# Differential attention on one core: Q and K of a head made between the softmax steps of the head before

**Trace summary.** How to read it: one execution, slowest core, us unless ns; L and a number is a source line. 1 busy time by engine, 2 the same in 40 slices (tenths; PEclk the granted TensorE clock), 3 DMA queues, 4 the chain that set the end, 5 groups by cost and what they waited for, 6 DMA issues and landing times. The chain is left out here.

```text
span 1862.9 us, 27679 instructions
## 1 busy us (share of the span) xinstructions
PE 1497.4 (80%) x7171; PEld 718.6 (39%) x7172; DVE 902.5 (48%) x1946; ACT 436.0 (23%) x890; POOL 360.1 (19%) x596
## 2 busy tenths in 40 slices
PE   5998897987997777887838998865977778878782
PEld 1334335543443333333314564533433333333331
DVE  1797246654654444545426026534544454544454
ACT  3022232121122222112214104520222222222222
POOL 1011023332122222222100000004322222222211
PEclk7999999898998889998968999987998998999897
DMA  8847755499999999999878200046999999999995
GB/s 340 320 173 272 268 178 227 164 381 384 388 379 381 392 382 382 366 366 386 317 259 326 90 0 23 1 168 247 383 403 398 411 395 379 373 405 392 372 357 189
DMA packets 108518, 559.63 MB, mean 300 GB/s; under 512 B 20720, under 2 KB 22304, under 8 KB 52654
## 3 DMA queue, kind: packets, MB, share of 16 engines
q1 hardware_dynamic: 86838, 515.53, 71.7%
q0 software_dynamic: 19200, 37.90, 6.2%
q10 hardware_dynamic: 2424, 5.53, 0.8%
HBM read 543.57 MB, written 32.10 MB: 309 GB/s over the span
## 5 line engine op out<-in xcount | busy, mean ns | idle before, releaser
L1772 PE MATMUL ps<-W,moe_xT 128*64 128x256 f32 x1984 | 283.7, 432 | 115.4 <-issue 72.3
L1855 DVE STREAM_TRANSPOSE att_qT<-att_v 32x256 f32<-32x256 f32 x616 | 268.1, 435 | 63.8 <-issue 48.4
L1772 PE MATMUL ps<-W,att_qT 128*64 128x256 f32 x1632 | 234.5, 433 | 73.9 <-issue 54.7
L1855 DVE STREAM_TRANSPOSE moe_xT<-moe_xg 32x256 f32<-32x256 f32 x528 | 229.7, 435 | 72.1 <-issue 49.8
L1772 PEld LDWEIGHTS ps<-W,moe_xT 128*64 128x64 f32 x1984 | 146.8, 148 | 252.4 <-issue 199.4
L1772 PEld LDWEIGHTS ps<-W,att_qT 128*64 128x64 f32 x1632 | 121.2, 149 | 186.2 <-issue 143.7
L1873 DVE TENSOR_TENSOR att_tmp<-att_tmp,ps 128x256 f32<-128x256 f32 x64 | 27.0, 421 | 236.7 <-ACT att_tmp L1898 236.5
L1873 DVE TENSOR_TENSOR moe_hf<-moe_sl,ps 128x256 f32<-128x256 f32 x64 | 26.9, 421 | 227.2 <-ACT moe_sl L1898 227.1
L1775 PE MATMUL ps<-W,att_qT 128*128 128x512 f32 x208 | 107.9, 664 | 19.4 <-issue 10.4
L1820 PE MATMUL ps<-W,moe_hfT 128*64 128x512 f32 x496 | 116.9, 592 | 3.0 <-issue 3.0
L1820 PE MATMUL ps<-W,att_pdT 128*64 128x512 f32 x408 | 96.5, 594 | 0.0
(11 more groups left out here) (347 smaller groups left out, 1640.3 us busy)
## 6 DMA issues: line engine op xcount, KB each, us to landing
W<-in_moe_w_gate SPq DMA_DIRECT2D x128, 1024.0 KB, 13.6
W<-in_moe_w_up SPq DMA_DIRECT2D x128, 1024.0 KB, 25.5
W<-in_moe_w_down SPq DMA_DIRECT2D x128, 1024.0 KB, 20.9
W<-in_ada_w SPq DMA_DIRECT2D x48, 1024.0 KB, 6.9
W<-in_da_w_qkv SPq DMA_DIRECT2D x6, 2048.0 KB, 10.4
W<-y_scratch SPq DMA_DIRECT2D x12, 1024.0 KB, 14.9
W<-in_cf_w_in SPq DMA_DIRECT2D x3, 2048.0 KB, 24.7
W<-y_scratch SPq DMA_DIRECT2D x12, 512.0 KB, 5.4
```

Of the source, the lines that this page charges most:

```text
L1772: mm = pe.matmul(up_bank(s)[j * SMALL:(j + 1) * SMALL, :, 0, :], xT[:, s % 2, k, 0:SMALL], up_weights(s, k)[:, :, j, :], start=(k == 0), s ...
L1855: last = dve.transpose(xT[p * BLK:(p + 1) * BLK, s % 2, :, t * BLK:(t + 1) * BLK], xg[t * BLK:(t + 1) * BLK, s, :].rearrange("t (k p) -> t ...
```

**Timings so far.**

| what | value |
|---|---|
| median of 3 runs | 1862.35 us (1858.76 to 1866.22) |
| profiled execution | 1864.64 us, span 1862.9 us |
| mean granted TensorE clock | 0.906 |
| TensorE busy over the span | 1497.4 us, 80% |
| VectorE busy over the span | 902.5 us, 48% |
| ScalarE busy over the span | 436.0 us, 23% |
| the products of Q and K (L1202) | 85.0 us, from 1046.0 us on |

**Reference program.**

```python
cos, sin = axial_rope_tables(n_lat)                       # 256 tokens
...
qx = apply_rope(da_queries(hx, da_w_qkv[j]), cos, sin)    # (1, 256, 8 heads, 2, 64)
kx, vx = da_keys_values(hx, da_w_qkv[j])
kx = apply_rope(kx, cos, sin)
kc, vc = da_keys_values(hc, da_w_qkv[j])
k_all = jnp.concatenate([kc, kx], axis=1)                 # 512 keys
v_all = jnp.concatenate([vc, vx], axis=1)
...
s = jnp.einsum('bqhcd,bkhcd->bchqk', qi, k) * scale
p = jax.nn.softmax(s, axis=-1)
pd = p[:, 0] - lam * p[:, 1]
o = jnp.einsum('bhqk,bkhe->bqhe', pd, v)
...
o = rms_norm(o, subln_g) * (1.0 - lam_init)
y = o.reshape(o.shape[0], o.shape[1], V_W) @ w_out
```

**Patch.** The products of head hd are cut into pieces and stand in TensorE's program between the scores, transposes and values of head hd - 1. Scores now use two pairs of PSUM banks, rotations one bank, and the values share banks 0 and 1 with Q and K. ScalarE's copies and VectorE's rope operations are ordered head by head too. VectorE does the maxima and then the weights of the same step, and after both steps of a head the rope of the next Q. The number of products, copies and vector operations stays the same.

```diff
@@ -1187,34 +1187,26 @@
         def rotate(u):
             hd, is_k = u // 2, u % 2
             pe.wait_ge(raw_out, u + 1)
-            if u >= 2:
-                pe.wait_ge(t2_done, u - 1)
+            if u:
+                pe.wait_ge(t2_done, u)
             src = kT[:, hd, 0:SEQ] if is_k else qT[:, hd, :]
-            pe.matmul(m.ps[:, 2 + u % 2, 0:SEQ], rot[:], src, start=True, stop=True).then_inc(turned, 1)
-
-        for u in range(UNITS):
+            pe.matmul(m.ps[:, 2, 0:SEQ], rot[:], src, start=True, stop=True).then_inc(turned, 1)
+
+        def project(u, ks):
             hd, is_k = u // 2, u % 2
             c, n = 2 * is_k + hd // 4, SEQ * (1 + is_k)
-            pe.wait_ge(w_in[c], 16)
-            if u >= 2:
-                pe.wait_ge(raw_out, u - 1)
-            for k in range(KC):
-                mm = pe.matmul(m.ps[:, u % 2, 0:n], score_weights(m, c)[:, k, (hd % 4) * P:(hd % 4 + 1) * P], m.hT[:, k, 0:n], start=(k == 0), stop=(k == KC - 1))
-            mm.then_inc(raw_done, 1)
-            if u == 0:
-                pe.wait_ge(consts_in, CONSTS)
-            else:
-                rotate(u - 1)
-        rotate(UNITS - 1)
-        pe.wait_ge(v_out, 2 * TT)
-        pe.wait_ge(roped, UNITS)
+            for k in ks:
+                mm = pe.matmul(m.ps[:, is_k, 0:n], score_weights(m, c)[:, k, (hd % 4) * P:(hd % 4 + 1) * P], m.hT[:, k, 0:n], start=(k == 0), stop=(k == KC - 1))
+            if ks[-1] == KC - 1:
+                mm.then_inc(raw_done, 1)
 
         def scores(a):
             hd, qt = a // 2, a % 2
-            if a >= 3:
-                pe.wait_ge(exp_done, 2 * (a - 2))
+            pe.wait_ge(roped, 2 * hd + 2)
+            if a >= 2:
+                pe.wait_ge(exp_done, 2 * (a - 1))
             for c in range(2):
-                mm = pe.matmul(m.ps[:, 2 * (a % 3) + c, :], qT[c * QK:(c + 1) * QK, hd, qt * P:(qt + 1) * P], kT[c * QK:(c + 1) * QK, hd, :], start=True, stop=True)
+                mm = pe.matmul(m.ps[:, 3 + 2 * (a % 2) + c, :], qT[c * QK:(c + 1) * QK, hd, qt * P:(qt + 1) * P], kT[c * QK:(c + 1) * QK, hd, :], start=True, stop=True)
                 mm.then_inc(s_done, 1)
 
         def turn_weights(a):
@@ -1222,26 +1214,61 @@
             if a:
                 pe.wait_ge(pT_out, a)
             for t in range(TT):
-                mm = pe.transpose(m.ps[:, 6, t * P:(t + 1) * P], p0[:, a % 2, t * P:(t + 1) * P], m.ident[:])
+                mm = pe.transpose(m.ps[:, 7, t * P:(t + 1) * P], p0[:, a % 2, t * P:(t + 1) * P], m.ident[:])
             mm.then_inc(pT_done, 1)
 
         def values(a):
+
             hd = a // 2
+            if a == 0:
+                pe.wait_ge(v_out, 2 * TT)
+            pe.wait_ge(raw_out, min(2 * hd + 3 if a % 2 == 0 else 2 * hd + 4, UNITS))
             pe.wait_ge(pT_out, a + 1)
-            if a:
-                pe.wait_ge(o_out, a)
             for t in range(TT):
-                mm = pe.matmul(m.ps[:, 7, 0:P], pdT[:, a % 2, t * P:(t + 1) * P], v[:, t, hd * P:(hd + 1) * P], start=(t == 0), stop=(t == TT - 1))
+                mm = pe.matmul(m.ps[:, a % 2, 0:P], pdT[:, a % 2, t * P:(t + 1) * P], v[:, t, hd * P:(hd + 1) * P], start=(t == 0), stop=(t == TT - 1))
             mm.then_inc(o_done, 1)
 
 
-        for a in range(2 * HEADS + 3):
-            if a < 2 * HEADS:
-                scores(a)
-            if 0 <= a - 2 < 2 * HEADS:
-                turn_weights(a - 2)
-            if a >= 3:
-                values(a - 3)
+        for hd in range(HEADS + 1):
+            a0, a1 = 2 * hd - 2, 2 * hd - 1
+            if hd >= 2:
+                values(a1 - 2)
+            if hd < HEADS:
+                pe.wait_ge(w_in[hd // 4], 16)
+                if hd >= 2:
+
+                    pe.wait_ge(o_out, a0 - 1)
+                elif hd:
+                    pe.wait_ge(raw_out, 1)
+                project(2 * hd, range(0, 4))
+            if hd:
+                rotate(2 * hd - 1)
+            if hd < HEADS:
+                project(2 * hd, range(4, KC))
+            if hd:
+                scores(a0)
+            if hd < HEADS:
+                pe.wait_ge(w_in[2 + hd // 4], 16)
+                if hd >= 2:
+                    pe.wait_ge(o_out, a1 - 1)
+                elif hd:
+                    pe.wait_ge(raw_out, 2)
+                project(2 * hd + 1, range(0, 4))
+            if hd:
+                scores(a1)
+            if hd < HEADS:
+                project(2 * hd + 1, range(4, 6))
+            if hd:
+                turn_weights(a0)
+            if hd < HEADS:
+                project(2 * hd + 1, range(6, KC))
+                if hd == 0:
+                    pe.wait_ge(consts_in, CONSTS)
+                rotate(2 * hd)
+            if hd:
+                values(a0)
+                turn_weights(a1)
+        values(2 * HEADS - 1)
         for qt in range(2):
             pe.wait_ge(o_norm, qt + 1)
             for k in range(KC):
@@ -1257,11 +1284,12 @@
             mm.then_inc(y_done, 1)
 
     def scalar(act):
-        for u in range(UNITS):
+        def raw_copy(u):
             hd, is_k = u // 2, u % 2
             act.wait_ge(raw_done, u + 1)
             dst = kT[:, hd, :] if is_k else qT[:, hd, :]
-            act.activation(dst, m.ps[:, u % 2, 0:SEQ * (1 + is_k)], ACT.Copy).then_inc(raw_out, 1)
+            act.activation(dst, m.ps[:, is_k, 0:SEQ * (1 + is_k)], ACT.Copy).then_inc(raw_out, 1)
+
         act.wait_ge(lam_sum, 2)
         act.activation(le[:], ls[:], ACT.Exp).then_inc(lam_exp, 1)
 
@@ -1270,30 +1298,39 @@
             if a >= 2:
                 act.wait_ge(pT_done, a - 1)
             for c, pc in enumerate((p0, p1)):
-                act.activation(pc[:, a % 2, :], m.ps[:, 2 * (a % 3) + c, :], ACT.Exp, bias=nm[:, a, c:c + 1], scale=scale,
+                act.activation(pc[:, a % 2, :], m.ps[:, 3 + 2 * (a % 2) + c, :], ACT.Exp, bias=nm[:, a, c:c + 1], scale=scale,
                                accum_out=sm[:, a, c:c + 1]).then_inc(exp_done, 1)
 
         def weights_copy(a):
             act.wait_ge(pT_done, a + 1)
             if a >= 2:
                 act.wait_ge(o_done, a - 1)
-            act.activation(pdT[:, a % 2, :], m.ps[:, 6, :], ACT.Copy).then_inc(pT_out, 1)
+            act.activation(pdT[:, a % 2, :], m.ps[:, 7, :], ACT.Copy).then_inc(pT_out, 1)
 
         def output_copy(a):
 
             act.wait_ge(o_done, a + 1)
             if a:
                 act.wait_ge(o_sq, a)
-            act.activation(osq[:], m.ps[:, 7, 0:P], ACT.Square, accum_out=ss8[:, a % 2, a // 2:a // 2 + 1]).then_inc(o_sq, 1)
-            act.activation(o[:, a % 2, (a // 2) * P:(a // 2 + 1) * P], m.ps[:, 7, 0:P], ACT.Copy).then_inc(o_out, 1)
-
-        for a in range(2 * HEADS + 3):
-            if 0 <= a - 2 < 2 * HEADS:
-                weights_copy(a - 2)
-            if a < 2 * HEADS:
-                exps(a)
-            if a >= 3:
-                output_copy(a - 3)
+            act.activation(osq[:], m.ps[:, a % 2, 0:P], ACT.Square, accum_out=ss8[:, a % 2, a // 2:a // 2 + 1]).then_inc(o_sq, 1)
+            act.activation(o[:, a % 2, (a // 2) * P:(a // 2 + 1) * P], m.ps[:, a % 2, 0:P], ACT.Copy).then_inc(o_out, 1)
+
+        for hd in range(HEADS + 1):
+            a0, a1 = 2 * hd - 2, 2 * hd - 1
+            if hd >= 2:
+                output_copy(a1 - 2)
+            if hd < HEADS:
+                raw_copy(2 * hd)
+            if hd:
+                exps(a0)
+                exps(a1)
+                weights_copy(a0)
+            if hd < HEADS:
+                raw_copy(2 * hd + 1)
+            if hd:
+                output_copy(a0)
+                weights_copy(a1)
+        output_copy(2 * HEADS - 1)
         for qt in range(2):
             act.wait_ge(o_sq, 2 * HEADS)
             act.activation(st8[:, qt, :], ss8[:, qt, :], ACT.Sqrt, bias=m.eps[:], scale=1.0 / P).then_inc(o_std, 1)
@@ -1321,22 +1358,23 @@
         dve.wait_ge(lam_step, 3)
         for i in range(2):
             dve.tensor_reduce(ls[:, i:i + 1], lj[:, i * QK:(i + 1) * QK], AX.X, ALU.add).then_inc(lam_sum, 1)
-        for u in range(UNITS):
+        dve.wait_ge(lam_exp, 1)
+        dve.tensor_tensor(nlam[:], le[:, 1:2], le[:, 0:1], ALU.subtract).then_inc(lam_step, 1)
+        dve.wait_ge(lam_step, 4)
+        dve.tensor_scalar(nlam[:], nlam[:], -lam_init, None, ALU.add).then_inc(lam_step, 1)
+        dve.wait_ge(lam_step, 5)
+
+        def rope(u):
             hd, is_k = u // 2, u % 2
             dst = kT[:, hd, 0:SEQ] if is_k else qT[:, hd, :]
             dve.wait_ge(turned, u + 1)
             if u:
                 dve.wait_ge(roped, u)
             dve.tensor_tensor(t1[:], dst, cosT[:], ALU.mult).then_inc(t1_done, 1)
-            dve.tensor_tensor(t2[:], m.ps[:, 2 + u % 2, 0:SEQ], sinT[:], ALU.mult).then_inc(t2_done, 1)
+            dve.tensor_tensor(t2[:], m.ps[:, 2, 0:SEQ], sinT[:], ALU.mult).then_inc(t2_done, 1)
             dve.wait_ge(t1_done, u + 1)
             dve.wait_ge(t2_done, u + 1)
```

(21 more changed lines are left out.)

**Estimate beforehand.** The prediction took TensorE alone to bind the steady heads, with the ends deciding: 11 + 7 x 17.0 + 17 = 147 us for the stage, 2 us more than before, giving 1865 us, range 1856 to 1876.

**After the run.** The kernel needs nearly the same time, 0.29% more.

The changed kernel takes 1866.05 us (median of 20 runs, 1860.75 to 1871.23), the kernel before 1859.89 us (20 runs, 1856.8 to 1866.22). The ratio is 1.0029, 95% interval 1.0020 to 1.0037: about 5.4 us slower (0.0029 x 1859.89). The busy times hardly moved: TensorE 1499.2 us against 1497.4, VectorE 904.7 against 902.5.

A forecast was written before the change was run, and what follows sets the result against it.

The forecast's parts named there:

- the bare products of the first head: Start of the stage: the first head is projection with nothing beside it, 11 us.
- TensorE alone would bind the steady heads: Steady heads: VectorE's softmax steps go under TensorE's projections; 17.0 us a head, against 17.1 before.
- A head would take 17.0 us: Steady head: 11.3 us of projection plus two softmax steps make 15.9 to 16.5 us; with new waits 17.0 us.
- about 0.7 us of waiting for ScalarE's copy: A head's second step: transposes and values follow each other with ScalarE's copy between, about 0.7 us idle.
- would just be hidden under TensorE's work: Steady head: two softmax steps in series, 4.66 us each, 9.3 us together, fit under about 9.7 us of TensorE work.
- The forecast's way to 1875 us: Seven heads: the 0.4 us margin is missed, TensorE waits 1 to 1.5 us more in each.
- The last head would take about 17 us: Last head, steps with nothing beside them: 4 us, 9.3 us of series and 4 us, together about 17 us.
- The part ahead of the first scores: Last head: values, rotation and rope before the softmax series, 4 us.
- the series up to the second transposes: Last head: two softmax steps one after the other, from maxima to transposes, 9.3 us.
- scores, transposes, values and copies: Last head: TensorE's products and the copies, counted beside the series, 4 us.
- The stage would take 147 us: Whole stage: 11 + 7 x 17.0 + 17 = 147 us, 2 us more than before.
- Nothing behind the stage depends on its order: Work after the stage: claimed not to depend on the stage's order; no size given.

**Why the prediction was right on the verdict and short on the size.**

The forecast was 1865 us, within 0.5% of the kernel before; measured were 1866.05 us, a ratio of 1.0029. The time agrees better than the reasoning: the forecast counted 2 us for the change, and the measured difference is 5.4 us (3.7 to 6.9). Part of the agreement is luck, since the three runs of before that were known had a median of 1862.35 us and twenty have 1859.89 us.

**The main cause of the loss is the last head, which the new order leaves alone.** The change interleaves heads 1 to 7 with the products of the next; the softmax steps of head 8 have none beside them. This head takes 18.51 us, with TensorE busy for 9.62 us of it. With the bare products of the first head it comes to 28.8 us, where one head with all filling and draining took 25.3 us before: 3.5 of the 5.8 us that the trace shows as lost up to the next stage. With VectorE taking both row maxima of the last head first, products with unread results in TensorE's waits there, and the values moved behind half of the next Q in the other heads, the kernel measured 0.9984 of the time before instead of 1.0029, and the last head took 14.30 us instead of 18.51.

A second, smaller cause is a new wait of 0.78 us in each head. Together with 0.10 us more work it outweighs the idle time that the change saves, and costs 1.5 us over seven heads. With the values moved behind half of the next Q, and nothing else changed, the kernel measured 1.0001 of the time before; its trace is 3.1 us shorter than that of the changed kernel up to the next stage. The two edits in the last head bring another 4.2 us there. Of the 5.8 us lost, the remaining 0.8 us lie behind the stage, and their cause stays open. The overlap itself is worth little, since TensorE had hardly been idle.

Point by point:

- *TensorE alone would bind the steady heads, and little could be won.* Right. VectorE's maxima and weights disappeared under the products, but TensorE had been idle for only some 0.3 us of each 2.91 us softmax step. A head took 11.27 us of products for Q and K and two such steps, 17.09 us, before and takes 17.37 us now.
- *A head would take 17.0 us: 15.9 to 16.5 us of work and about 0.7 us of waiting for ScalarE's copy.* The wait is there, with 0.78 us; the work is 16.59 us, above the stated span, and it had been 16.49 us before. This is the larger of two terms that came out too small: 17.37 instead of 17.0 us, 2.1 us over seven heads. The saved idle time, about 0.6 us a head, is more than eaten. With the values moved behind half of the next Q the head took 16.88 us, which shows the wait as real cost. The page Perfetto Trace Analysis of the Trainium skill says, in its section Identifying Performance Opportunities, that matmul busy time is not a good measure of how close one is to the limit, because pipelined instructions look smaller in the trace. In this trace a group looks longer and not smaller: the scores are shown as 1.13 us long, while the next product starts 1.05 us after them.
- *The two softmax steps, which VectorE now works off one after the other (9.3 us), would just be hidden under TensorE's work, by 0.4 us.* Right. In the steady head VectorE ends the second weights 0.54 us before TensorE comes to their transposes, and no transpose waits. The forecast's way to 1875 us, a wait of 1 to 1.5 us here in each head, did not happen.
- *The last head would take about 17 us, and the stage would end 2 us later.* This is the other term that was too small: 18.51 us, 1.5 us more. The part ahead of the first scores took 2.9 us instead of 4, the series up to the second transposes 9.9 instead of 9.3, and scores, transposes, values and copies 5.7 instead of 4. The forecast had TensorE's work behind the series at full clock. But while TensorE waits 3.88 us for the first weights the granted clock falls from 1.00 to 0.50, and it stays there to the end of the stage. Products put into the waits, with results that nobody reads, kept it at 1.00 to the end of the last head and took 2.04 us off, so that it came to 16.47 us. The Trainium skill, on its page TensorE: Matmul & The Clock Gate, Part 1, says that "the default state is throttled, and activity releases the throttle". The trace agrees, with 0.70 mean clock where TensorE was busy for 9.62 of 18.51 us, and 1.00 where the fillers made it 12.47 of 16.49 us.
- *The stage would take 147 us, 2 us more than the 145.4 us of before.* It took 149.9 us, and the kernel before 144.9 us: its first product of Q starts at 1046.46 us and not at 1046.0. The bare products of the first head, counted as 11 us, took 10.3 us, which hides part of what the two terms above missed.
- *Nothing behind the stage depends on its order.* In the trace of the changed kernel this stretch is 0.8 us longer, and the output product is charged 28.95 instead of 28.12 us. That the order did this is not shown. In every trace the granted clock is at 0.50 when the output's transposes begin, after a wait of 3.8 us that the kernel before has too. It was back at 1.00 after 6.1 us of work in the changed kernel and after 4.5 us in the kernel before. With both maxima first in the last head, whose end was at 0.50 as well, it was back after 4.4 us, and the output product took 28.12 us. What sets this delay stays open.

Order and clock hang together in the last head. With the maxima taken early but the clock down, the last weights were ready 2.9 us earlier and the head ended only 1.50 us earlier, because values at the slow clock, 1.84 us, stood in TensorE's way. With the clock up alone it was 2.04 us, with both 4.21 us, more than the sum of 3.54 us. What a change costs in a drain can't be added up part by part there.

Not tried: a bank of its own for the values of the first step, which would take away the 0.28 us that the moved values met (all eight banks are in use).

**What to carry to other kernels.**

Before two stages are interleaved, take the idle time of the engine that will bind, here 0.3 us of 2.91 us a step, as the most that can be won in the steady rounds, and subtract every new place where two products with a copy between them stand next to each other. Then look at the rounds at the ends: an order within a round that is hidden in the middle (maxima after weights) is exposed in the last one, which deserves an order of its own. And time TensorE's work behind a wait of several microseconds at the clock that the trace shows after such waits.

**What the runs showed of the hardware that had not been expected.**

The granted clock of TensorE in the changed kernel, in stretches of the last head and the output product:

```profile
1180.00:1182.00 2.00, 1.29 (x7) 0.23 (x4) 1.39 (x2) 0.03 (x1) 0.00 (x0) 1.00 0.00 0
1182.00:1184.00 2.00, 0.00 (x0) 0.00 (x0) 0.48 (x3) 1.42 (x4) 0.00 (x0) 0.93 0.00 0
1184.00:1186.00 2.00, 0.83 (x4) 0.71 (x4) 1.97 (x3) 0.00 (x0) 0.00 (x0) 0.50 0.00 0
...
1190.00:1192.00 2.00, 1.47 (x7) 1.06 (x6) 0.00 (x0) 1.03 (x4) 0.00 (x0) 0.50 0.00 0
...
1200.00:1204.00 4.00, 4.00 (x12) 2.58 (x11) 0.00 (x0) 2.23 (x2) 0.00 (x0) 0.50 0.01 4
1204.00:1210.00 6.00, 6.00 (x15) 2.71 (x14) 0.00 (x0) 0.00 (x0) 0.00 (x0) 0.98 0.00 0
```

In the course of one wait of 3.88 us the clock fell to 0.50, the lower of its two levels (1.2 GHz), and it stayed there for 20 us, over the work of the last head and further waits of 2.28, 0.78 and 3.80 us. TensorE was at work for 1.47 of 2 us at 1190 us and the clock did not return; it returned at 1204.2 us, in product work without a gap that began at 1198.10 us.

In the kernel before, a wait of 3.06 us in the filling also ended with the clock at 0.50. TensorE then worked without a gap from 1144.43 us on, and the clock was back 3.4 us later:

```profile
1143.00:1145.00 2.00, 0.57 (x3) 0.57 (x4) 1.93 (x4) 1.01 (x4) 0.00 (x0) 0.87 0.00 0
1145.00:1147.00 2.00, 2.00 (x7) 0.65 (x5) 1.86 (x6) 1.42 (x4) 0.00 (x0) 0.50 0.00 0
1147.00:1149.00 2.00, 2.00 (x14) 1.52 (x12) 1.63 (x4) 1.11 (x3) 0.00 (x0) 0.78 0.00 0
```

How much work passes before the clock is back differs between traces that look alike. In all six it is at 0.50 when the transposes of the output begin, behind a wait of 3.8 us, and from there TensorE works without a gap:

| kernel | clock at the end of the last head | back at 1.00 after, us of work | output product, us |
|---|---|---|---|
| before | 1.00 | 4.5 | 28.12 |
| changed | 0.50 | 6.1 | 28.95 |
| values of a second step moved | 0.50 | 5.9 | 28.83 |
| both maxima first in the last head | 0.50 | 4.4 | 28.12 |
| waits of the last head filled | 1.00 | 4.8 | 28.30 |
| all three edits | 1.00 | 2.9 | 27.70 |

The rows of the kernel with both maxima first, from the first transposes of its last head to the end of that head, and then from the output's transposes on:

```profile
1184.39:1192.59 8.20, 6.07 (x24) 5.03 (x24) 1.42 (x4) 2.26 (x8) 0.00 (x0) 0.50 0.00 0
...
1195.82:1200.25 4.43, 4.43 (x18) 3.91 (x19) 1.28 (x2) 1.83 (x2) 0.00 (x0) 0.50 0.01 4
1200.50:1205.00 4.50, 4.50 (x12) 1.97 (x11) 0.00 (x0) 0.15 (x1) 0.00 (x0) 1.00 0.00 0
```

The length of the output product follows the time of return, and the return does not follow the clock of the last head. So work that nobody needs was worth 2.04 us there. The 0.65 us by which the output product was shorter in that trace lie within what this delay varies by, 27.70 to 28.95 us.
